# The experts' gate and up as three rounded products, with weights split on the chip for each block

### Which function is being tuned?

```python
h = rmsnorm(x, g_ffn)
idx, wts = hierarchical_route(h, w_grp, b_grp, w_exp, b_exp)   # 2 experts for each token
# the pairs are sorted by expert, and each expert's are padded to blocks of 128 rows
def expert_block(args):
    xb, e = args
    return (jax.nn.silu(xb @ w_gate[e]) * (xb @ w_up[e])) @ w_down[e]
# w_gate, w_up: (32, 1024, 512), w_down: (32, 512, 1024), all float32
x = x + sum over the two experts of wts * expert_block(...)
```

### What was edited?

- **Rounded products.** Gate and up are computed as in phase project: high and low parts of rows and of weights, three products of 8 matmuls each. Down stays in float32.
- **Weights split on the chip, for each block.** The raw weights stay in `wg` and `wu`. For each block ScalarE writes `gh`/`uh`, the weights times `g_ffn`, rounded; VectorE writes `gl`/`ul`, the same product less the high part. There is one buffer for each of the four. So the gain `g_ffn` is in the weights now, not in the rows.
- **Rows.** The raw rows are transposed; ScalarE rounds them to `xh`, VectorE makes `xl`. The root of the norm is computed once in `phase_merge` (`rB`), transposed with the logits, and stored behind each row of `x2_d` in 16 further columns; the gather brings it along. Silu takes it as its scale and the gating multiplies by it.
- **Order on TensorE.** In the loop, block i's gated rows are transposed, then gate and up of block i+1, the rows of block i+2, and down of block i. One gate and up more than there are blocks is computed.
- **Buffers.** `W_SLOTS` goes from 3 to 2. Gate and up are loaded in halves, each released by VectorE's split. The second slots of gate and up serve as scratch in `phase_route`, so only expert 0's gate and up and two experts' down are loaded there.
- **Route.** It also computes for every block how many loads must have landed (`w_need`) and which slot to read (`w_at`).

```diff
@@ phase_merge @@
+                    act.wait_ge(s["r2"], i + 1)
+                    nc.scalar.activation(rT[:, :], rB[R_ROW:R_ROW + 1, :], ACT.Copy).then_inc(s["rT_ok"], 1)
                     act.wait_ge(s["lg_mm"], i + 1)
...
-                    nc.vector.tensor_tensor(t["logits"][:, ds(i * TB, TB), :], quad(b[7][:, 0:TB * NR], NR), bc_mid(bias_r[:, :], TB),
+                    turned = quad(b[7][:, 0:TB * RW], RW)
+                    nc.vector.tensor_copy(t["rstd"][:, ds(i * TB, TB), :], bc(turned[:, :, R_ROW], R_COLS))
+                    nc.vector.tensor_tensor(t["logits"][:, ds(i * TB, TB), :], turned[:, :, 0:NR], bc_mid(bias_r[:, :], TB),
@@ phase_route, behind the placing of the slots @@
+                link(v.tensor_scalar(ends[:, :], ends[:, :], float(P), None, ALU.mult))
+                link(v.tensor_tensor(passed[:, :, :], bc(starts[:, 0:SLOT_BLOCKS], NE), bc_mid(ends[:, :], SLOT_BLOCKS), ALU.is_ge))
+                link(v.tensor_reduce(need[:, :].unsqueeze(2), passed[:, :, :], axis=AX.X, op=ALU.add))
+                link(v.tensor_scalar(need[:, :], need[:, :], 1.0, float(NE), ALU.add, ALU.min))
+                link(v.tensor_scalar(t["w_need"][:, :], need[:, :], 16.0, None, ALU.mult))
+                for j in range(2):
+                    link(v.tensor_reduce(odd[:, :, j:j + 1], passed[:, :, j::2], axis=AX.X, op=ALU.add))
+                link(v.tensor_tensor(need[:, :], odd[:, :, 0], odd[:, :, 1], ALU.subtract))
+                link(v.tensor_scalar(t["w_at"][:, :], need[:, :], float(KD), None, ALU.mult))
...
+                load_down(sp, t, 0)
+                sp.dma_start(t["x2_d"][:, D:D + R_COLS].rearrange("(j p) d -> p j d", p=P), t["rstd"][:, :, :]).then_inc(rstd_out, 16)
+                load_down(sp, t, 1)
+                sp.wait_ge(rstd_out, 16)
@@ phase_experts, SyncE @@
+                for e in range(1, NE):
+                    if e >= W_SLOTS:
+                        used = sp.value_load(nb[0:1, NE + e - 1:NE + e], min_val=1, max_val=MAX_MOE)
+                        chunks = used * HK
+                    for name, src, split in (("wg", "we_gate", gl_ok), ("wu", "we_up", ul_ok)):
+                        for half in range(2):
+                            sp.wait_ge(t[name + "_in"][half], 16 * e)
+                            if e >= W_SLOTS:
+                                sp.wait_ge(split[half], chunks)
+                                sp.sem_inc(s["load_next"], 1)
+                            load_half(sp, t, name, src, e, half)
+                    if e >= W_SLOTS:
+                        sp.wait_ge(wd_used[e % W_SLOTS], e // W_SLOTS)
+                        load_down(sp, t, e)
@@ phase_experts, ScalarE @@
+                def split(i, hi, w, loaded, need, at, used):
+                    for half in range(2):
+                        act.wait_ge(loaded[half], need)
+                        if half == 0:
+                            wait(act, used, i)
+                        for k in range(half * (KD // 2), (half + 1) * (KD // 2)):
+                            nc.scalar.activation(hi[:, k, :], w[:, ds(at + k, 1), :], ACT.Copy, scale=gf[:, k:k + 1]).then_inc(
+                                s["gh_ok" if hi is gh else "uh_ok"], 1)
...
+                with act.Fori(0, last) as i:
+                    need = act.value_load(t["w_need"][0:1, ds(i + 2, 1)], min_val=16, max_val=16 * NE)
+                    at = act.value_load(t["w_at"][0:1, ds(i + 2, 1)], min_val=0, max_val=KD)
+                    split(i + 2, gh, wg, t["wg_in"], need, at, s["gh_used"])
+                    silu(i + 1)
+                    rows_hi(i + 2)
+                    split(i + 2, uh, wu, t["wu_in"], need, at, s["uh_used"])
+                    out(i)
@@ phase_experts, VectorE @@
+                def split(i, lo, hi, w, at, hi_ok, lo_ok, used):
+                    wait(dve, used, i)
+                    for k in range(KD):
+                        dve.wait_ge(hi_ok, i * KD + (k + 1))
+                        nc.vector.scalar_tensor_tensor(lo[:, k, :], w[:, ds(at + k, 1), :], gf[:, k:k + 1], hi[:, k, :].bitcast(F32),
+                                                       ALU.mult, ALU.subtract).then_inc(lo_ok[k // HK], 1)
...
+                with dve.Fori(0, last) as i:
+                    at = dve.value_load(t["w_at"][0:1, ds(i + 2, 1)], min_val=0, max_val=KD)
+                    turned(i)
+                    split_g(i + 2, at)
+                    gated(i + 1)
+                    rstd(i + 2)
+                    rows_lo(i + 2)
+                    split_u(i + 2, at)
@@ phase_experts, TensorE @@
+                def product(i, bank, hi, lo, hi_ok, lo_ok, hi_used, done):
+                    pe.wait_ge(s["xh_ok"], i * 2 + 2)
+                    for k in range(KD):
+                        pe.wait_ge(hi_ok, i * KD + (k + 1))
+                        nc.tensor.matmul(bank[:, :], xh[:, k, :], hi[:, k, :], start=(k == 0), stop=False)
+                    pe.wait_ge(s["xl_ok"], i * 2 + 2)
+                    for k in range(KD):
+                        last = nc.tensor.matmul(bank[:, :], xl[:, k, :], hi[:, k, :], start=False, stop=False)
+                    last.then_inc(hi_used, 1)
+                    for k in range(KD):
+                        pe.wait_ge(lo_ok[k // HK], i * HK + (k % HK + 1))
+                        last = nc.tensor.matmul(bank[:, :], xh[:, k, :], lo[:, k, :], start=False, stop=(k == KD - 1))
+                    last.then_inc(done, 1)
...
+                for e in range(NE):
+                    q = e % W_SLOTS
+                    pe.wait_ge(t["wd_in"][q], 16 * (e // W_SLOTS + 1))
+                    pe.sem_inc(s["load_next"], 1)
+                    with pe.Fori(0, blocks) as j:
+                        i = first + j
+                        gated_T(i)
+                        if e < NE - 1:
+                            gate(i + 1)
+                            up(i + 1)
+                            rows_T(i + 2)
+                            down(i, q)
+                        else:
+                            rows_T(i + 2)
+                            down(i, q)
+                            gate(i + 1)
+                            up(i + 1)
+                    done = first + blocks
+                    if e < NE - 1:
+                        blocks, first = count(e + 1)
+                    pe.wait_ge(s["y_mm"], done)
+                    pe.sem_inc(wd_used[q], 1)
```

More of the change, by code:

```diff
@@ L1686, in _, with load_half, load_down @@
                 dve.wait_ge(s["lg_ok"], NBLK)
-W_SLOTS = 3
+W_SLOTS = 2
 SLOT_BLOCKS = MAX_MOE + 2
[L1693 to L1697, removed]
+R_COLS = 16
+R_ROW = 64
+def load_half(sp, t, name, src, e, half):
+    first = half * (KD // 2)
+    at = e % W_SLOTS * KD + first
+    rows = t[src][0, e].rearrange("(k p) n -> p k n", p=P)
+    sp.dma_start(t[name][:, at:at + KD // 2, :], rows[:, first:first + KD // 2, :]).then_inc(t[name + "_in"][half], 16)
+def load_down(sp, t, e):
+    q = e % W_SLOTS
+    sp.dma_start(t["wd"][q][:, :, :], t["we_down"][0, e].rearrange("(k p) n -> p k n", p=P)).then_inc(t["wd_in"][q], 16)
 def phase_route(nc, t):
@@ L1965, in _ @@
-                norm(0)
-                with act.Fori(0, n) as i:
-                    load_set(nc, SILU_SET)
+                last = last_block(act)
+                def split(i, hi, w, loaded, need, at, used):
+                    for half in range(2):
+                        act.wait_ge(loaded[half], need)
[4 more added lines that the diff above has]
+                                s["gh_ok" if hi is gh else "uh_ok"], 1)
@@ new lines, in gate, with up, gated_T @@
+                def gate(i):
+                    wait(pe, s["sg_ok"], i)
+                    product(i, bg, gh, gl, s["gh_ok"], gl_ok, s["gh_used"], s["g_mm"])
+                def up(i):
+                    wait(pe, s["a_ok"], i)
+                    product(i, bu, uh, ul, s["uh_ok"], ul_ok, s["uh_used"], s["u_mm"])
+                def gated_T(i):
+                    pe.wait_ge(s["a_ok"], i + 1)
+                    wait(pe, s["aT_ok"], i)
+                    for k in range(KE):
+                        last = nc.tensor.transpose(ba[:, k * P:(k + 1) * P], a[:, k * P:(k + 1) * P], ident)
+                    last.then_inc(s["aT_mm"], 1)
@@ L2064, in _, with down @@
+                def down(i, q):
+                    pe.wait_ge(s["aT_ok"], i + 1)
+                    wait(pe, s["y_ok"], i * 2)
+                    for c in range(2):
+                        for k in range(KE):
+                            last = nc.tensor.matmul(by[c][:, :], aT[:, k, :], wd[q][:, k, c * BLK:(c + 1) * BLK],
+                                                    start=(k == 0), stop=(k == KE - 1))
+                    last.then_inc(s["y_mm"], 1)
                 rows_T(0)
-                of_next = counts(0)
+                gate(0)
@@ L2066, in _ @@
+                up(0)
+                rows_T(1)
+                blocks, first = count(0)
```

(4 more changed lines are left out.)

269 lines of the change are left out of this document (130 added, 139 removed).

### What did one profiled run look like?

How to read it: one execution, slowest core, us unless ns; L and a number is a source line. 1 busy time by engine, 2 the same in 40 slices (tenths; PEclk the granted TensorE clock), 3 DMA queues, 4 the chain that set the end, 5 groups by cost and what they waited for, 6 DMA issues and landing times. The chain is left out here.

```text
span 3954.4 us, 46723 instructions
## 1 busy us (share of the span) xinstructions
PE 3480.0 (88%) x15656; PEld 2487.5 (63%) x15656; DVE 1577.3 (40%) x2203; ACT 1434.7 (36%) x2728; POOL 839.3 (21%) x779
## 2 busy tenths in 40 slices
PE   7999999999968888888887798897499999999980
PEld 5778888888757777777776444343355656556550
DVE  5454000000078888888887234443411111111116
ACT  4552110110167676767675111122023223223222
POOL 5111111111143444343442201120010111011010
PEclk9999999999989999999999899997699999999995
DMA  6112221212132012201200602210565565777838
GB/s 191 64 55 74 80 80 64 80 64 80 64 74 51 27 48 56 51 27 48 56 23 22 222 35 95 106 42 22 207 237 202 210 245 205 261 253 266 320 112 345
DMA packets 240021, 470.55 MB, mean 119 GB/s; under 512 B 22640, under 2 KB 101488, under 8 KB 231536
## 3 DMA queue, kind: packets, MB, share of 16 engines
q1 hardware_dynamic: 221136, 400.14, 29.7%
q0 software_dynamic: 18720, 68.17, 4.5%
HBM read 365.51 MB, written 102.76 MB: 118 GB/s over the span
## 5 line engine op out<-in xcount | busy, mean ns | idle before, releaser
L1075 POOL TENSOR_TENSOR C_att<-C_sig,C_prod 128x512 f32<-128x512 f32 (+2 forms) x320 | 336.9, 1059 | 517.0 <-DVE C_prod L1138 406.3
L351 PE MATMUL B_bank_acc<-h_h_hi,B_w_hi 128*128 128x512 f32 x1376 | 371.2, 392 | 0.0
L351 PE MATMUL B_bank_acc<-h_h_lo,B_w_hi 128*128 128x512 f32 x1376 | 367.8, 389 | 0.0
L351 PE MATMUL B_bank_acc<-h_h_hi,B_w_lo 128*128 128x512 f32 x1376 | 367.8, 389 | 0.0
L2039 PE MATMUL G_bank_g<-w_wg,G_hT 128*128 128x512 f32 x704 | 313.6, 598 | 25.0 <-PE G_bank_y L2056 23.6
L2044 PE MATMUL G_bank_u<-w_wu,G_hT 128*128 128x256 f32 x1408 | 311.1, 379 | 0.0
L2056 PE MATMUL G_bank_y<-w_wd,G_aT 128*128 128x512 f32 x704 | 309.4, 592 | 0.0
L2044 PEld LDWEIGHTS G_bank_u<-w_wu,G_hT 128*128 128x128 f32 x1408 | 267.5, 190 | 55.1 <-issue 21.0
L351 PEld LDWEIGHTS B_bank_acc<-h_h_hi,B_w_hi 128*128 128x128 f32 x1376 | 258.3, 188 | 57.0 <-issue 3.8
L351 PEld LDWEIGHTS B_bank_acc<-h_h_lo,B_w_hi 128*128 128x128 f32 x1376 | 258.3, 188 | 53.8
L351 PEld LDWEIGHTS B_bank_acc<-h_h_hi,B_w_lo 128*128 128x128 f32 x1376 | 258.3, 188 | 53.8
(11 more groups left out here) (316 smaller groups left out, 5917.4 us busy)
## 6 DMA issues: line engine op xcount, KB each, us to landing
w_wg<-in_we_gate_dram SPq DMA_DIRECT2D x32, 2048.0 KB, 10.4
w_wu<-in_we_up_dram SPq DMA_DIRECT2D x32, 2048.0 KB, 15.3
w_wd<-in_we_down_dram SPq DMA_DIRECT2D x32, 2048.0 KB, 21.4
proj_d<-B_cols_area SPq DMA_DIRECT2D x44, 1024.0 KB, 4.4
B_w<-in_w_in_dram SPq DMA_DIRECT2D x44, 512.0 KB, 4.5
E_gates<-proj_d SPq DMA_DIRECT2D x16, 1024.0 KB, 8.0
H_y<-y_d SPq DMA_DIRECT2D x16, 1024.0 KB, 20.7
C_d_qkvT<-proj_d SPq DMA_DIRECT2D x16, 768.0 KB, 4.8
```

What stands on the lines that cost most here:

```text
L351: last = nc.tensor.matmul(acc[s][j][:, :], x[s][:, k, :], y[:, k, j * BLK:(j + 1) * BLK], start=(k == 0 and n == 0), stop=(k == KD - 1 and ...
L1075: nc.gpsimd.tensor_tensor(att[s % NATT][:, first:BLK], sig[s % NSIG][:, first:BLK], prod[s % NPROD][:, first + 1:BLK + 1], ALU.mult).then_ ...
```

### How long did it take before?

| what | value |
|---|---|
| median of 3 runs | 3956.06 us (3950.38 to 3958.14) |
| the profiled execution, its own time | 3956.09 us |
| its span, first to last instruction | 3954.4 us |
| mean granted TensorE clock | 0.94 |
| TensorE busy | 3480.0 us, 88% |
| VectorE busy | 1577.3 us, 40% |
| ScalarE busy | 1434.7 us, 36% |
| GpSimd busy | 839.3 us, 21% |
| moved by DMA | 470.55 MB, 119 GB/s over the span |

### What happened to the run time?

Faster: a run takes 2.7% less time than it did.

The changed kernel takes 3847.1 us (3845.27 to 3848.45, 4 runs), the kernel before on the same chip 3957.1 (3950.38 to 3959.99, 4 runs): ratio 0.973, interval 0.9718 to 0.9742. Forecast were 3850 us and 0.973. The profiled execution took 3848.45 us, its span 3846.8. A second profile of each kernel, taken later, gives the spread.

| kernel | route begins | route | experts | last stage |
|---|---|---|---|---|
| before, both profiles | 2777.0, 2773.2 | 58.5, 58.3 | 1025.6, 1025.4 | 93.3, 92.7 |
| changed, both profiles | 2771.6, 2772.3 | 63.5, 63.5 | 916.2, 914.8 | 95.6, 96.6 |

A forecast was written before the change was run, and what follows sets the result against it. TensorE was taken to set the pace, transfers close behind. The expert stage falls from 1011.7 to 895.5 us, 116.2 gained; less 6.3 for route, merge and end and 3.9, 106.0 off 3956.09: forecast 3850, range 3815 to 3897.

The forecast's parts named there:

- The products: Expert stage, TensorE: 48 rounded matmuls at 226.7 ns, 10.88 us instead of 13.77 per block, a block of 19.06.
- more than forecast: Rival: 214.7 ns per matmul gives 3827 us, with no loss to transfers 3815; chance 0.11.
- The splitting: Expert stage: ScalarE 14.5 us and VectorE 13.6 per block, both hidden behind the 19 us of products.
- The weights' buffers: Where single-block experts meet, with two slots: 21.3 us each against TensorE's 20.06, 12 us over 10 meetings.
- What counts there is volume: Single-block experts: 7.34 MB each keeps the DMA engines busy 20.0 us, taking 21.9 at a share of 0.91.
- this chain only just touches: Where one-block experts meet: gate's load, splits, silu and gating lead to transposes at about 21 us, against TensorE's 20.6.
- Filling: Start of the expert stage: rows land after 6.3 us, first gate and up precede the loop, which begins at about 24.7.
- Route: Route stage: new comparison, sums and small operations take 8.6 us; VectorE's 3.94 us wait for TensorE covers part, 4.7 added.
- The edit leaves it alone: Last stage, without products, moving 366 GB/s at a share of 0.91: claimed untouched by the change.
- Transfers bind: Rival: single-block experts stay at 22.9 us, 3893 in all, or near 3914 with load costs not overlapped; chance 0.13.
- Splitters bind: Rival: VectorE splits at 1.05 us each make the next gate's begin 0.7 us late per block, 3881; chance 0.08.
- Slower: Rival: 32 matmuls per block behind waits cost 0.32 us each, 3.0 us more per block, 3978; chance 0.06.

The follow-up runs named there:

- The order experiment: Changed kernel with the next expert's gate and up asked for ahead of the wait for the down slot: 3842.4 us, ratio 0.9724.
- one-pass kernel: Changed kernel with only the first of three rounded products kept for gate and up, all splits and loads staying: 3676.51 us.

### Why the prediction held, point by point

The forecast of the total was right and several terms were not; their errors cancelled, and part of that was luck. In us, of the changed kernel's first profile:

| step | predicted | measured |
|---|---|---|
| 43 blocks on TensorE | 43 x 19.06 + 3.9 = 823.5 | 43 x 19.40 = 834.2 |
| 31 changes of expert | 31 | 31 x 0.81 = 25.1 |
| waits and lower clock in the loop | 12 | 865.3 - 859.3 = 6.0 |
| start of the stage to the loop | 24.7 | 28.05 |
| the last block, to the end of its down product | 8.2 | 8.6 |
| the stage so far, the sum of these | 899.4 | 901.9 |
| route | +4.7 | +4.96 |
| last stage | 0 | +2.3 (+3.9 in the second profiles) |

From the start of the route on, 107 us were forecast and 102 measured (58.5 + 1025.6 + 93.3 less 63.45 + 916.2 + 95.6). The first profiles come to 107.6 only because before also spent 5.4 us more ahead of the route, where the forecast had the change cost 1; timed on one chip afterwards, the gain is 103.7 us, not 110. The forecast of 106 lies between.

- *The products.* 226.7 ns from the earlier trace rows should have been 233.3, mis-sized by 3%: 48 x 6.6 ns = 0.32 us per block and 13.6 in all, the largest error. In the first row of the table it shows as 10.7, since the other steps of a block came out a little shorter. The lower bound of 214.7 was further off. "0.09 more" for the first matmul of a block was right (1.95 us for the first eight instead of 1.87) and is within the 19.40. (The rival "more than forecast" prices 214.7 ns at 0.53 us per block where the text above it has 0.58; the latter follows from 48 x 12 ns.)
- *The splitting.* ScalarE's 0.72 was the duration of a copy, and 0.71 was measured; VectorE's 0.67 was an eighth of a row of eight, and eight splits take 5.44 us, 0.67 again (row below). The step that failed is the sum of ScalarE, 14.5: it added durations that overlap; the trace has 12.4. VectorE's 13.6 was right, 31.9 us in a window of 48 or 13.4 per block. That both hide was right, with more room on ScalarE than I gave it.

```profile
3608.38 5.44 DVE L2065 SCALAR_TENSOR_TENSOR G_ul<-w_wu,G_gf,G_uh 128x512 fp32r<-128x512 f32 x8
```

- *The weights' buffers.* That volume binds at a share of 0.91 failed: the trace shows 0.98, and 1.00 where TensorE has less to do. The 0.91 came from a window of 93 us with the last stage's start and end in it; without them that stage had 0.95 before the change too. So "What counts there is volume" failed, and "this chain only just touches" was the right reading: asking for gate earlier took the waits away with the volume unchanged. The order experiment shows the cost, 3.9 us of waits and 1.5 in the slow stretch behind one of them.
- *Filling.* 6.3 us for the first rows was taken from a stage start without loads beside it. The change puts four there, and the gather lands at 10.0; with them held back the forecast 24.7 is met by 24.5. I had costed their landing and not what they delay.
- *Route.* 8.5 us of work were measured where 8.6 were forecast, less the 3.94 of cover; 4.96 net: right. *Merge* +1 can't be told from the spread. A change of expert costs 0.81 us instead of the 1.0 read before the change; with the waits that is what made up for the products.
- *"The edit leaves it alone"*, of the last stage, failed. I counted the removed table loads as gone from the loop and did not ask which table the next stage would find.
- *Rivals.* "Transfers bind" failed at 20.2 us per single expert, not 22.9; five loads in 20.2 us at a share of 0.98 leave no room for 4 us of further fixed cost. The 2.0 us that the prediction takes from the Trainium skill (DMA: Bandwidth & Descriptors, Anatomy of one DMA) is a fit to transfers that GpSimd issues; these loads come from SyncE. "Splitters bind" is refuted by the one-pass kernel's 12.75 us. "Slower", a price for each wait, is refuted by the distances: 233.3 ns in the pass with a wait before each matmul (L2148, last of gate) and in the one without (L2144) alike.

### What carries over to other kernels?

Take a matmul's price from the distance of starts and expect a few per cent between two places with the same shapes. When a loop stops using a function table, ask which table the stage behind it inherits. When loads are moved to a stage's start, count what small transfer stands beside them, and put new steps of a serial chain where it already waits.

### What did the runs show of the hardware that I had not expected?

- Rounded matmuls of 128x512 stand 226.7 ns apart in one phase and 233.3 in another, whatever bank or stationary tile they use.
- Plain loads of 4 MB issued 0.4 us after the stage's start moved the landing of a gather of 0.5 MB from 6.5 to 10.0 us.
- Transfers beside a busy TensorE reached a share of 0.98 at 360 GB/s, 1.00 at 368 with one pass instead of three, and 386 GB/s at 0.95 in the last stage.
- A wait of 2.18 us on TensorE was followed by a stretch of 2 us at a granted clock of 0.50, and by full speed again 6 us after its end.
- Ln and Exp in turn got a table load each, 1.283 us every time, in the kernel whose loop left another table loaded, and none where it left theirs.
